# A two-layer gMLP/HGRN2 step on eight cores: the forget and input products come before q, with a ring of four weight blocks

## What was changed

- TensorE's order in a unit becomes f and i, q, z_b and so on; the weights lie in that order. Four transposes of decayed keys follow q's last four groups, one each, and four follow the first four z_b groups; scores and all that follows them begin two groups earlier.
- ScalarE writes the frames' exponential straight into q's place in bf16. It takes silu of q afterwards into an f32 buffer, and VectorE, not GpSimd, multiplies the two. In layer 0, ScalarE copies every second block of i in place of VectorE.
- The ring has four weight blocks. To make room, some tiles share memory, and one scratch block of the sums of squares goes away.
- GpSimd makes the final norm's sums at the end of the unit, following the updates of x, and no longer at the beginning of the next one.

```diff
-NW = 3
+NW = 4
-B_Q, B_FI, B_ZB, ... = 0, 2, 6, ...
+B_FI, B_Q, B_ZB, ... = 0, 4, 6, ...
+def i_on_scalar(l, k):
+    return l == 0 and k % 2 == 1
...
 # TensorE
+for name in fi_order(NB):
+    ...                               # f and i, as before
 for h in range(8):
     ...
-    fm_group(("q", u, h), w_, h % 4, h_, t_q, t_q.at(u, (h + 1) * nq), made=(t_h, ns) if h == 0 else None)
+    fm_group(("q", u, h), w_, h % 4, h_, t_q, t_q.at(u, h + 1))
+    if h >= 4:
+        kt(h - 4)
-for name in fi_order(NB):
-    ...
 for i, (kind, k) in enumerate(dense_order(NB)):
     ...
-    if 1 <= i <= 4:
-        kt(2 * i - 2)
-        kt(2 * i - 1)
-    n = (i - 6) // 2
+    if i < 4:
+        kt(4 + i)
+    n = (i - 4) // 2
     if i % 2 == 0 and 0 <= n < NS:
         scores_and_update(n)
...
 # ScalarE
-for h in range(8):
-    e.activation(out=qx[:, h, :, 0:64], in_=halves(pbank[("q", u, h)])[:, :, 0, :], func=AF.Silu)
-    e.activation(out=q_second(h, NB), in_=quarters(pbank[("q", u, h)])[:, :, 2:4, :], func=AF.Silu)
 for s in range(9):
     ...
-    e.activation(out=C(r)[:, :T], in_=C(r)[:, :T], func=AF.Exp, scale=-1.0)
+    e.activation(out=qx[:, h, :, 0:64], in_=halves(C(r))[:, :, 0, :], func=AF.Exp, scale=-1.0)
+    e.activation(out=q_second(h, NB), in_=quarters(C(r))[:, :, 2:4, :], func=AF.Exp, scale=-1.0)
+    for k in i_after(NB, s):
+        if i_on_scalar(l, k):
+            e.activation(out=itok[...], in_=pbank[("i", u, k)], func=AF.Copy)
 factors(1)
+for h in range(8):
+    if h >= 2:
+        e.wait_ge(t_qx.sem, t_qx.at(u, (h - 1) * nq))
+    e.activation(out=xn[:, h % 2, :T], in_=pbank[("q", u, h)][:, :T], func=AF.Silu)
...
 # VectorE, after the recurrence's loop
+for h in range(8):
+    e.wait_ge(t_q.sem, t_q.at(u, h + 1))
+    e.wait_ge(t_Eq.sem, t_Eq.at(u, (h + 1) * nq))
+    e.tensor_tensor(out=qx[:, h, :, 0:64], in0=qx[:, h, :, 0:64], in1=halves(xn[:, h % 2, :])[:, :, 0, :], op=ALU.mult)
+    e.tensor_tensor(out=q_second(h, NB), in0=q_second(h, NB), in1=quarters(xn[:, h % 2, :])[:, :, 2:4, :], op=ALU.mult)
+    if h >= 4:
+        k_tokens(h - 4)
...
 # GpSimd
-casts(u, 0)
-if u and UNITS[u - 1][1] == 1:
-    final_sums(UNITS[u - 1][0])
-casts(u, 1)
 for s in range(9):
-    if s >= 1:
-        framed(s - 1)
     ...
     if s >= 5:
         decayed(s - 5)
-        if q["p"]:
-            crossed(s - 5)
-for h in range(4, 8):
-    decayed(h)
+for h in range(8):
+    if h >= 4:
+        decayed(h)
     if q["p"]:
         crossed(h)
...
 norm_sums(u + 1)
+if l == 1:
+    casts(u, 21)
+    final_sums(t)
 casts(u, 23)
```

More of the change, by code:

```diff
@@ L64, in weight_order @@
     return out
-ADA_AFTER = [1, 6, 7, 9, 11, 13]
+ADA_AFTER = [5, 6, 7, 9, 11, 13]
 def kept_at(b):
@@ L105, in i_after, with i_counts @@
     return [int(fi[n][1:])] if n < len(fi) and fi[n][0] == "i" else []
+def i_on_scalar(l, k):
+    return l == 0 and k % 2 == 1
+def i_counts(NB, l):
+    n = sum(i_on_scalar(l, k) for k in range(2 * NB))
+    return n, 2 * NB - n
 def dense_order(NB):
@@ L205, in build_nc @@
         full = sem("psum_full")
-        t_q = tick("silu_q", 16, 8); t_zb = tick("silu_zb", 8, 4); t_e = tick("exp_f", 8); t_L = tick("ln_f", 8)
-        t_sg = tick("sigmoid_f", 8, first=NPT); t_lf = tick("log_f", 8, first=NPT); t_Eq = tick("exp_q", 8); t_ek = tick("exp_k", 8); t_fac = tick("factors", 2)
+        t_q = tick("silu_q", 8); t_zb = tick("silu_zb", 8, 4); t_e = tick("exp_f", 8); t_L = tick("ln_f", 8)
+        t_sg = tick("sigmoid_f", 8, first=NPT); t_lf = tick("log_f", 8, first=NPT); t_Eq = tick("exp_q", 16, 8); t_ek = tick("exp_k", 8); t_fac = tick("factors", 2)
         t_gv = tick("gelu_v", 8, 4); t_Zb = tick("state_bf16", 32); t_sq = tick("o_squared", 32, 16)
@@ L211, in build_nc @@
         t_rf = tick("rstd_final", 2, first=NT); t_h = tick("h_chunk", 8, 32); t_cst = tick("act_const", 0)
+        s_ia = sem("i_scalar")
+        s_id = sem("i_vector")
         t_xn = tick("x_normed", 8); t_w = tick("ln_k", 8); t_sc = tick("scan", 8)
-        t_ext = tick("ends", 8); t_rel = tick("rel", 8); t_id = tick("i_tok", 8, 4); t_kt = tick("kd_tok", 8)
+        t_ext = tick("ends", 8); t_rel = tick("rel", 8); t_qx = tick("q_rel", 16, 8); t_kt = tick("kd_tok", 8)
         t_bn = tick("bn", 12, 6); t_vn = tick("v_normed", 4); t_vo = tick("v_affine", 0, 4); t_at = tick("A_masked", 32, 16)
@@ L229, in build_nc, with i_ticks @@
         d_s0 = sem("d_s0"); d_so = sem("d_so"); d_bc = sem("d_bc"); d_vo = sem("d_vo")
+        def i_ticks(u, k=None):
+            na = nd = 0
+            for t, l in UNITS[:u]:
+                a, d = i_counts(shape_of(t)["NB"], l)
+                na, nd = na + a, nd + d
+            if k is None:
+                return na, nd
+            l = UNITS[u][1]
+            return na + sum(i_on_scalar(l, j) for j in range(k + 1)), nd + sum(not i_on_scalar(l, j) for j in range(k + 1))
         order = weight_order()
@@ L253, in build_nc @@
         where, nfull, used = {}, {}, {}
-        ada_land = [a[:, :, :].rearrange("p a b -> p (a b)") for a in (vtok, itok, kdT, gu, ktl)] + [fr[:, 4:8, :].rearrange("p a b -> p (a b)").bitcast(BF16)]
+        ada_land = [a[:, :, :].rearrange("p a b -> p (a b)") for a in (vtok, itok, kdT, gu, szb)] + [S[:, :, :, :].rearrange("p l h v -> p (l h v)").bitcast(BF16)]
         bsp_out = [a[:, 2 * k:2 * k + 2, :].rearrange("p a b -> p (a b)").bitcast(F32).rearrange("p (c t) -> p c t", c=8) for a in (vtok, gu4) for k in range(2)]
@@ L272, in bank @@
                 if freed[i] is not None:
-                    e.wait_ge(freed[i][0].sem, freed[i][1])
-                freed[i] = (tick_, value)
+                    e.wait_ge(*freed[i])
+                freed[i] = (tick_.sem if isinstance(tick_, Tick) else tick_, value)
                 where[tag] = i
@@ L351, in ada_block, with kt @@
                     done(w)
+                for name in fi_order(NB):
+                    k = int(name[1:])
+                    if name[0] == "f":
+                        if k % 4 == 0:
+                            wf, vf = weights()
+                        fm_group(("f", u, k), vf, k % 4, h_, t_w, t_w.at(u, k + 1), made=(t_h, ns) if k == 0 else None)
+                        if k % 4 == 3:
+                            done(wf)
+                    else:
+                        if k % NB == 0:
+                            wi, vi = weights()
+                        tok_group(("i", u, k), vi, k % NB, s_ia if i_on_scalar(l, k) else s_id, i_ticks(u, k)[0 if i_on_scalar(l, k) else 1])
+                        if k % NB == NB - 1:
+                            done(wi)
+                    if name == "i0" and u and UNITS[u - 1][1] == 1:
+                        tf = UNITS[u - 1][0]
+                        stat(("final", tf), t_fs, tf, shape_of(tf)["T"])
+                def kt(h):
+                    e.wait_ge(t_kd.sem, t_kd.at(u, (h + 1) * (1 if q["p"] else 2)))
+                    pt = bank(("kt", u, h), t_kt, t_kt.at(u, h + 1))[:, :].bitcast(BF16)
+                    for tb in range(4):
+                        ins = e.transpose(pt[:, tb * 128:(tb + 1) * 128], kd[:, h % 4, tb * 128:(tb + 1) * 128], identb[:])
+                    closes(("kt", u, h), ins)
                 for h in range(8):
@@ L371, in pe_prog @@
                         closes(("rows", v), e.matmul(p_[:, :], lhsT=onesD[:], rhs=xT[1][:, v, :], start=True, stop=True))
-                for name in fi_order(NB):
[L374 to L384, removed]
-                        if k % NB == NB - 1:
-                            done(wi)
-                    if name == "i0" and u and UNITS[u - 1][1] == 1:
-                        tf = UNITS[u - 1][0]
-                        stat(("final", tf), t_fs, tf, shape_of(tf)["T"])
-                def kt(h):
-                    e.wait_ge(t_kd.sem, t_kd.at(u, (h + 1) * (1 if q["p"] else 2)))
-                    pt = bank(("kt", u, h), t_kt, t_kt.at(u, h + 1))[:, :].bitcast(BF16)
-                    for tb in range(4):
-                        ins = e.transpose(pt[:, tb * 128:(tb + 1) * 128], kd[:, h % 4, tb * 128:(tb + 1) * 128], identb[:])
-                    closes(("kt", u, h), ins)
                 def scores_and_update(k):
@@ L422, in scores_and_update @@
                     if k == 0:
-                        e.wait_ge(t_id.sem, t_id.at(u, 2 * NB))
+                        e.wait_ge(s_ia, i_ticks(u + 1)[0])
+                        e.wait_ge(s_id, i_ticks(u + 1)[1])
                     if b == 0:
@@ L577, in act_prog @@
                 ns = len(q["segs"])
-                for h in range(8):
-                    if q["p"]:
[L580 to L583, removed]
+                nq = 2 if q["p"] else 1
                 if u == 0:
@@ L610, in act_prog @@
                         e.activation(out=ktl[:, h, :T], in_=W(r)[:, :T], func=AF.Exp, scale=1.0, bias=lnoml[:, h:h + 1] if l else 0.0)._wait_ge(t_arg.sem, t_arg.at(u, s)).then_inc(t_ek.sem, 1)
```

(106 more changed lines are left out.)

34 lines of the change are left out of this document (13 added, 21 removed).

## The program it belongs to

```python
h = RMSNorm(x) * (1 + scale) + shift
u, v, z_a, q, f, i, z_b, g_a, g_b = split(h @ w_in)      # 1024 columns each
# branch A
y_a = gelu(u) * (tril(W_s) LN(gelu(v)) + b_s) * silu(z_a)
# branch B: 8 heads, state S of 128x128 for each head
f = lb + (1 - lb) * sigmoid(f);  k = 1 - f
S_t = diag(f_t) S_{t-1} + k_t i_t^T
o_t = S_t^T silu(q_t)
y_b = RMSNorm_head(o) * silu(z_b)
# merge
m = sigmoid(g_a) * (y_a @ w_pa) + sigmoid(g_b) * (y_b @ w_pb)
x = x + gate * (m @ w_o)
# after the last layer: y = RMSNorm(x) * final_g
```

## The kernel as it stood

| | |
|---|---|
| median of 3 runs | 3775.8 us |
| profiled execution, its time and its span | 3774.69 us, 3773.1 us |
| TensorE matmul busy, granted clock in the mean of the core | 3267.7 us (87%), 0.941 |
| VectorE, ScalarE, GpSimd busy | 2049.8 (54%), 1615.9 (43%), 1729.7 us (46%) |
| moved by DMA | 583.88 MB, mean 155 GB/s |
| VectorE for one head of the recurrence besides the scan, from 1728 to 2520 us: L770, L777, L778, the copy of i L781 | 681, 356, 971, 678 ns |
| GpSimd's second multiplication of q by the frames' exponential (L995), same stretch | 869 ns |

### One profiled run, no edit

The page is one execution under the profiler, slowest core; times in us unless marked ns, Lnnn a source line. Parts: engine busy times, 40 slices in busy tenths (PEclk is TensorE's granted clock), DMA queues, the critical chain, the costliest instruction groups (busy, mean ns, idle before and its releaser), DMA issues.

```text
span 3773.1 us, 57688 instructions; the slowest of 8 cores (3750.3 to 3773.1 us)
## 1 busy us (share of the span) xinstructions
PE 3267.7 (87%) x18738; PEld 1630.8 (43%) x19070; DVE 2049.8 (54%) x3731; ACT 1615.9 (43%) x3900; POOL 1729.7 (46%) x1980
## 2 busy tenths in 40 slices
PE   4778687888979998998989898989899989998766
PEld 2333343434434453444444444444444545444545
DVE  2634444537465565547383746465655556564554
ACT  2413425336243445445353526363534454543352
POOL 2632434536274453636462625464644545553232
PEclk9889898999999999999999999999999999999888
DMA  9778577676755336344444343434443333445655
GB/s 170 164 154 169 139 181 147 136 170 185 172 176 168 140 129 184 115 160 151 152 159 157 108 152 111 147 124 175 141 159 133 134 140 119 146 151 182 215 206 168
DMA packets 90895, 583.88 MB, mean 155 GB/s; under 512 B 9456, under 2 KB 20080, under 8 KB 25456
## 3 DMA queue, kind: packets, MB, share of 16 engines
q1 hardware_dynamic: 75920, 471.11, 35.1%
q0 software_dynamic: 14688, 109.06, 17.0%
HBM read 606.35 MB, written 78.64 MB: 182 GB/s over the span
## 4 chain that ended last, share of the span: by engine, by line
PE 46%; POOL 19%; DMA 11%; issue 10%; DVE 8%; ACT 5%; SPq 0%; another core or an unknown queue 0%; POOLq 0%; ACTq 0%; DVEq 0%
PE pb L334 38%; DMA sb_wb<-wall 7%; POOL sb_fr L1010 4%; PE pb L341 3%; POOL sb_kd L979 3%; POOL sb_qx L995 2%; POOL sb_xa L918 2%; DMA sb_wb<-wsc 2%; POOL sb_qx L994 2%; POOL sb_qx L988 1%; DVE sb_S L803 1%; DVE sb_st L820 1%; POOL sb_xa L920 1%; DMA wsc<-sb_wb 1%; DMA sb_gu<-wall 1%
## 5 line engine op out<-in xcount | busy, mean ns | idle before, releaser
L334 PE MATMUL pb<-sb_h,sb_wb 128*128 128x512 bf16 (+1 forms) x6739 | 1522.9, 375 | 167.0 <-DMA sb_wb<-wall 94.5
L334 PEld LDWEIGHTS pb<-sb_h,sb_wb 128*128 128x128 bf16 x6912 | 675.8, 100 | 909.8 <-issue 254.6
L341 PE MATMUL pb<-sb_wb,sb_h 128*128 128x512 bf16 x3169 | 801.4, 402 | 84.7 <-DMA sb_wb<-wall 60.3
L869 DVE SCALAR_TENSOR_TENSOR sb_fr<-sb_fr,pb 128x512 f32<-128x512 f32 (+1 forms) x288 | 189.5, 658 | 740.4 <-PE pb L334 740.4
L341 PEld LDWEIGHTS pb<-sb_wb,sb_h 128*128 128x128 bf16 x3264 | 326.4, 102 | 467.7 <-issue 153.7
L672 ACT ACTIVATE sb_fr<-pb 128x512 f32<-128x512 f32 (+1 forms) x288 | 165.2, 573 | 798.6 <-PE pb L334 725.1
L1010 POOL TENSOR_TENSOR sb_fr<-sb_fr 128x512 f32<-128x512 f32 (+1 forms) x144 | 174.2, 1210 | 490.9 <-DVE sb_fr L778 490.8
L918 POOL TENSOR_TENSOR sb_xa<-sb_x 128x512 f32<-128x512 f32 (+1 forms) x216 | 221.8, 1032 | 328.4 <-DVE sb_x L882 322.6
L770 DVE TENSOR_TENSOR sb_fr<-pb,sb_fr 128x512 f32<-128x512 f32 (+1 forms) x144 | 93.7, 651 | 307.4 <-ACT sb_fr L603 307.4
L903 POOL DMA_DIRECT2D sb_wb<-wall x94 | 56.6, 604 | 445.0 <-PE pb L334 351.3
L334 PE MATMUL pb<-sb_kdT,sb_wb 128*128 128x512 bf16 (+1 forms) x1146 | 258.5, 368 | 0.3
(11 more groups left out here) (150 smaller groups left out, 4820.3 us busy)
## 6 DMA issues: line engine op xcount, KB each, us to landing
sb_wb<-wsc SPq DMA_DIRECT2D x344, 1024.0 KB, 5.6
sb_wb<-wall POOLq DMA_DIRECT2D x94, 1024.0 KB, 11.1
wsc<-sb_wb SPq DMA_DIRECT2D x48, 1024.0 KB, 9.5
yp<-sb_x SPq DMA_DIRECT2D x8, 2048.0 KB, 11.4
sb_x<-xp SPq DMA_DIRECT2D x7, 2048.0 KB, 11.2
sb_Bsp<-bspd SPq DMA_DIRECT2D x18, 512.0 KB, 6.8
sb_x<-xp POOLq DMA_DIRECT2D x1, 2048.0 KB, 11.4
sb_x<-spw POOLq DMA_DIRECT2D x1, 2048.0 KB, 57.8
```

The costliest lines, as they stand in the source:

```text
L334: ins = e.matmul(p_[:, :T], lhsT=w_[:, kc, j * 128:(j + 1) * 128], rhs=src[:, kc, :T], start=kc == 0, stop=kc == 7)
L341: ins = e.matmul(p_[:, :], lhsT=h_[:, kc, tb * 128:(tb + 1) * 128], rhs=w_[:, kc, :], start=kc == 0, stop=kc == 7)
L869: e.scalar_tensor_tensor(out=gate[k % 4][:, :T], in0=gate[k % 4][:, :T], scalar=1.0, in1=pbank[where[("pm", u, k)]][:, :T], op0=ALU.add, o ...
```

## A guess before measuring

Other engines were taken to limit TensorE where the change acts, and weights the first four units. Gains of 120, 30 and 20 us, about 170 off 3775.8, gave 3605 us, range 3525 to 3690.

## On the chip

Faster: a run takes 7.5% less time than it did.

The changed kernel takes 3497.5 us (median) against 3776.4: ratio 0.925, 95% interval 0.9175 to 0.9325, 279 us less. One of its four runs (3538.8 us), and some runs of most other kernels here, fell in a slower state of the chip; the ratios are of the other runs alone, so a difference of medians and one of ratios can differ by several us. The profiled execution has a span of 3481.6 us, TensorE busy for 3180.5 us (91%), VectorE 2109.6 (61%), ScalarE 1587.0 (46%), GpSimd 1521.4 us (44%), a granted clock of 0.965 and 168 GB/s. The bytes are the same (583.90 MB).

The account below looks back on a forecast made before the run.

Parts of the forecast that it names:

- the middle units: Twelve later prompt units: q's dense work covers the gap, leaving about 10 us gained in each, 120 us in sum.
- the ring: First four units, limited by weights: a fourth block starts loads earlier but moves no fewer bytes; given 30 us.
- the two sample units and the rest: Two sample units and fewer stalls elsewhere: given 20 us together.
- The gap in the middle units: 24 us after f and i, TensorE busy 13.8 us: loss at least 10, nearer 13 us; q's 14 us covers it.
- The 2 to 3 us a unit of new waiting on VectorE: Recurrence: VectorE takes over q's multiplications and q waits in PSUM for ScalarE, costing 2 to 3 us a unit.
- The way to a slower kernel: Unit openings: f recurrence a 10 us bubble in 18 units, ScalarE's late q reads 4 us; about 3860 us; slower 0.04.

## Afterwards

### Why the time fell by 279 us where 171 were forecast

**The main cause is the fourth weight block, and it was priced at 30 us.** The forecast was a sum: 120 us for the middle units, 30 us for the ring, 20 us for the two sample units and the rest. For the ring it said that in the first units the transfer of weights is the limit, and that a fourth block lets loads start earlier but moves no fewer bytes. The bytes are indeed the same (583.9 MB). But a DMA share of 0.73 was not a limit: in the changed kernel the same unit ran at 0.89 and took 217.4 us in place of 253.0. Before, 27% was idle while GpSimd held casts back for a free slot (292.5 us in the first five units). The changed kernel with its ring put back to three took 3714 us, 217 us more than with four; the kernel before with nothing but the fourth block took 3655 us, ratio 0.967, 125 us less than with three. So the block is worth 125 us alone and 217 us together with the rest, and the rest is worth some 65 us alone (3714 against 3776, ratio 0.982) and 159 us or so with the block (the ratios 0.967 and 0.925, times 3776). This is the step that failed: the size of the ring's term. The waiting of GpSimd's casts for a slot, 351 us over the whole run before, stood in the prediction's own evidence and was given no price. The Trainium skill, Perfetto Trace Analysis, section Optimization Strategy, says that the same gap repeating on the engine that should be saturated can mean that there is not enough memory for the next tile, the number of buffers among the reasons; the first units bear it out, with TensorE's waits for cast weights at 144 us with three blocks before and 56 with four in the whole change.

**The two gains are more than additive where both limits meet.** In the first five units, by the median of the eight cores, the ring alone took 92 us off, the rest alone 3, and both together 159. The waits show how: with three blocks in the new order TensorE waits 198 us for cast weights; with four blocks in the old order it waits 40 us for them, but the transposes wait for GpSimd's keys (36.0 us, against 19.7 in the kernel before). The prediction added its terms one by one, as if each unit had one limit.

**The sample units** were given part of 20 us; they gained 29.9 (312.3 to 282.4), with the ring alone 31.7 (280.6), and with all but the ring they lost 8.6 (320.9). Such a unit reads its 24 blocks in 153 to 160 us before, where a middle unit has some 198, and TensorE's waits for blocks there were 37.9 us before, 10.4 in the changed kernel and 47.4 with its ring put back. So they too lived from the ring.

**The gap in the middle units was read rightly.** In the kernel before, a stretch of 24 us follows the dense f and i products, in which GpSimd made the keys and TensorE worked for 13.8 us. The prediction took it for a loss of 10 us at least and nearer 13, and said that q's 14 us of matmuls cover it. Units that do not follow a last layer, and so have no final sums before them, went from 196.0 and 197.8 to 182.7 and 185.0 us, 13 us each, and the transposes' wait went from 40.2 to 0.5 us in four units. Of the 13 us, 5 to 7 hang on the multiplications of q: with them put back on GpSimd, in the new order, the kernel took 3575 us, about 80 us more, because GpSimd then reached its last keys late again. No run has them moved in the old order, so what the new order is worth by itself is not shown.

**The 2 to 3 us a unit of new waiting on VectorE did not come; another cost did.** TensorE waited 3.0 us in all in two units without final sums, and these have their whole 13 us. VectorE's operations in the recurrence became shorter (its scan from 1608 to 1389 ns, its subtraction from 971 to 692), and ScalarE took part of its copies; no run separates the two. What the prediction left out is the final norm's sums, which now run at the end of a unit and into the next. GpSimd finishes them 14.8 us into the unit, and the recurrence, which now opens the unit, waits for GpSimd's first argument. Half of the middle units gained only 2 to 3 us for that (200.5 to 197.5, 198.2 to 196.0). With the sums cut to one square that argument came 6.0 us into the unit and the kernel took 3400 us, about 90 us less than the changed kernel; with TensorE's part of that norm merely moved later it took 3483 us, no different within its interval. So the time is lost on GpSimd, and not at TensorE's wait of up to 10.8 us where the profile shows it. The eleven middle prompt units gained 100 us, 9.1 each. That this is near the 10 forecast is partly luck: it is a full gain in one half and almost none in the other.

**The way to a slower kernel** that was named, the recurrence as a bubble of 10 us in each of 18 units, is what the units behind final sums show, but only those: in the others TensorE is busy for 28.84 of the first 29 us.

### What to carry to other kernels

A DMA share of 0.7 with waits for data on one side and waits for a free slot on the other was here a buffer problem and not a bandwidth problem: price the slot wait before saying that more buffers move no more bytes. When work is put in front of a gap, look at what the neighbouring engines still do at the new place of the stage that comes first; a wait that moves from one engine to another shows at the consumer, and only leaving out the producer's work tells whose it is. Two changes to two limits of the same stretch should be priced together, since each alone may gain little.

### What the runs showed of the hardware that was not expected

VectorE's subtraction in the recurrence, the same shapes and types, took 971 ns in the mean before (L778) and 692 ns after (L796). It still took 692 ns in the kernel in which GpSimd makes the multiplications of q, but behind the recurrence and not beside it, and 1004 ns in the kernel before with four weight blocks. So it is GpSimd's multiplication beside it that lengthens it, by 40% in the mean. The Trainium skill, GPSIMD Engine Reference, section Specifications, says that GpSimd shares its SBUF interfaces with VectorE, with contention for those of VectorE's instructions that run in a 2-port mode or have two inputs in SBUF; this subtraction has two, and the measurement agrees. VectorE's addition, which reads one of its inputs from PSUM, took 681 ns before and 685 after.

The single instructions show more than the mean. In the kernel before, a subtraction that begins first, and one that begins second:

```profile
2276.85 0.69 DVE L778 TENSOR_TENSOR sb_fr<-sb_fr,sb_dd 128x512 f32<-128x512 f32 x1
2276.88 1.20 POOL L994 TENSOR_TENSOR sb_qx<-sb_qx,sb_fr 128x256 bf16<-128x256 bf16 x1 [1.35 <-ACT sb_fr L611]
...
2294.58 0.68 POOL L994 TENSOR_TENSOR sb_qx<-sb_qx,sb_fr 128x256 bf16<-128x256 bf16 x1 [1.35 <-ACT sb_fr L611]
2294.63 1.17 DVE L778 TENSOR_TENSOR sb_fr<-sb_fr,sb_dd 128x512 f32<-128x512 f32 x1
```

The one that begins first runs at its own pace, and the other waits for it. Of the 32 subtractions from 1728 to 2520 us, four had no GpSimd instruction beside them and seven began before GpSimd's multiplication or within 5 ns of it: all eleven took 691 to 694 ns. The other 21 began 48 ns or more into an instruction of GpSimd; they took 1060 to 1174 ns and ended 543 to 549 ns after that instruction did.

The multiplication of q has two prices on VectorE for the same reason, and its means of 608 and 784 ns hide them. In the four units of the changed kernel 24 of its 64 instructions began with no GpSimd instruction running and took 410 to 426 ns; the 40 that began behind one took 834 to 932. On GpSimd, in the run that has it behind the recurrence, the means are 684 and 671 ns. So undisturbed it is faster on VectorE, but as the kernels run, the two means add up to about the same (1392 and 1355 ns). What the move gained is that another engine does it.
